# A two-layer transformer on one core: narrower key unit, 512-column value units, head weights behind the turn, forget-gate sums one unit later

## The diff under test

- **Key unit.** Unit 3 now has one block of 24 matmuls. ACT writes the swapped copy itself, in two more operations that move 64 partitions to the other 64. The forget-gate sums move behind unit 4, DVE's copy of them (`cumtok`) to its step k = 4 and the B bias to k = 6. Turn 0 now waits until both copies of the sums are out, since it uses the same banks.
- **Value units.** Two consecutive units now hold 512 columns, the first for the upper half of the 1024 inputs, the second for the lower. `to_halves` does 24 matmuls of 512 columns a unit, block 0 of the tokens into ps4, block 1 into ps5. ACT copies both out behind the second unit, block 0 as soon as its half is done (`val_ps`).
- **Head weights.** `sub_g` has one number a partition and is multiplied in where ACT and DVE split the turned tiles of turn 4. The factors of the left four heads are applied by DVE in one operation, those of the right four by ACT in four. Tile 0 waits for the left (`head_left`), tile 1 for the right (`src_rdy`). The squares of block 0 begin when four of its heads are in PSUM (`o_left`). The transposes of tiles 0 and 1 stand inside values 7, behind head 4.

```diff
-                    11: [("values", 6, 11), ("turn", 7, 0)]}]
+                    11: [("values", 6, 10), ("turn", 7, 0)]}]
...
-                    elif t == 4 or half == 1:
+                    elif half == 1:
                         pe.wait_ge(src_rdy, 2 * (t - 2) + tb + 1)
+                    elif t == 4:
+                        pe.wait_ge(head_left, tb + 1)
...
+            def to_halves(k, second, seen, i):
+
+                h, l = as_half(whi, k), as_half(wlo, k)
+                for tb in range(TB):
+                    if not second:
+                        pe.wait_ge(in_ev, seen + i - 1 + tb)
+                    t = slice(tb * P, tb * P + P)
+                    for n in range(4):
+                        kt = 4 * second + n
+                        r = three(ps[4 + tb][:, :], xth[:, kt, t], xtl[:, kt, t], h[:, n, :], l[:, n, :],
+                                  kt == 0, kt == KT - 1)
+                    if second and tb == 0:
+                        r.then_inc(val_ps, 1)
+                return r
...
-                    r = to_cols(k, 4 + i % 2, width) if width else to_rows(k, 4 + i % 2, 3 if k == K_IN_O else None)
+                    if width == 512:
+                        r = to_halves(k, i % 2, seen, i)
+                    elif width:
+                        r = to_cols(k, 4 + i % 2, width)
+                    else:
+                        r = to_rows(k, 4 + i % 2, 3 if k == K_IN_O else None, range(1 if k == 3 else 2))
                     r.then_inc(w_used, 1)
-                    if k == 3:
+                    if k == 4:
                         cumulate()
...
             def turn_probs(g):
                 n = TR_BEFORE[g]
+                if g == 0:
+                    pe.wait_ge(cumtok_rdy, 1)
+                    pe.wait_ge(cum_rdy, 1)
...
+                    if (g, h) == (6, 3):
+                        r.then_inc(o_left, 1)
+                    if (g, h) == (7, 4):
+                        turn(4, (0, 1), False)
...
-            project(0, [256] + 7 * [None] + [256, 256])
+            project(0, [256] + 7 * [None] + 2 * [512])
...
-            project(K_IN_O, 8 * [None] + 4 * [256])
+            project(K_IN_O, 8 * [None] + 4 * [512])
...
+            def evac_values(o, i, pair):
+
+                for tb in range(TB):
+                    if tb == 0:
+                        act.wait_ge(val_ps, pair + 1)
+                    else:
+                        act.wait_ge(w_used, i + 1)
+                    A(o[:, tb, :], ps[4 + tb][:, :], ACT.Copy).then_inc(in_ev, 1)
...
                 elif i == 3:
-                    r = A(ka[:, :, :], b, ACT.Copy)
+                    A(ka[:, 0, :], b[:, 0, :], ACT.Copy)
+                    A(ka[0:64, 1, :], b[64:128, 0, :], ACT.Copy)
+                    r = A(ka[64:128, 1, :], b[0:64, 0, :], ACT.Copy)
...
-                if k == 3:
+                if k == 4:
                     act.wait_ge(cum_ps, 2)
                     A(cum_t, ps[7][0:8, 0:TOK], ACT.Copy).then_inc(cum_rdy, 1)
...
                         root(tb, var[:, tb, :], P)
+                        act.wait_ge(fac_rdy, tb + 1)
+                        for h in range(4, 8):
+                            r = A(acc[:, tb, h * P:(h + 1) * P], heads_in_psum(tb)[h], ACT.Copy,
+                                  scale=std[:, tb, h:h + 1])
+                        r.then_inc(src_rdy, 1)
                         turned(4, (2 * tb, 2 * tb + 1))
...
                 if qblk == 0:
-                    dve.wait_ge(o_ps, VALUE_ORDER.index(6) + 1)
                     for half, bank in enumerate(OUT_BANKS[6]):
-                        r = dve.tensor_copy(spare[:, half * 512:(half + 1) * 512], ps[bank][:, :])
...
+                        if half == 0:
+                            dve.wait_ge(o_left, 1)
+                        else:
+                            dve.wait_ge(o_ps, VALUE_ORDER.index(6) + 1)
+                        link(dve.tensor_copy(spare[:, half * 512:(half + 1) * 512], ps[bank][:, :]))
...
-                for h, o in enumerate(heads_in_psum(qblk)):
-                    r = dve.scalar_tensor_tensor(out=acc[:, qblk, h * P:(h + 1) * P], in0=o,
-                                                 scalar=std[:, qblk, h:h + 1], in1=sub_g,
-                                                 op0=ALU.mult, op1=ALU.mult)
-                r.then_inc(src_rdy, 1)
...
+                dve.wait_ge(fac_rdy, qblk + 1)
+                dve.tensor_tensor(acc[:, qblk, 0:512].rearrange("p (h n) -> p h n", h=4),
+                                  ps[OUT_BANKS[6 + qblk][0]][:, :].rearrange("p (h n) -> p h n", h=4),
+                                  std[:, qblk, 0:4].unsqueeze(2).to_broadcast([P, 4, P]), ALU.mult).then_inc(head_left, 1)
...
-                if k == 5:
+                if k == 6:
                     dve.wait_ge(cum_in, 16)
```

More of the change, by code:

```diff
@@ L292, in trunk @@
         std_rdy = sem("std_ready")
+        o_left = sem("first_block_left_heads_in_psum")
+        fac_rdy = sem("head_factors_ready")
+        head_left = sem("left_heads_ready")
         sum_rdy = sem("branch_sum_ready")
@@ L572, in turned, with to_rows @@
                 pe.wait_ge(xtl_rdy, 4 * t + i + 1)
-            def to_rows(k, bank, t=None):
+            def to_rows(k, bank, t=None, blocks=range(2)):
                 h, l = as_cols(whi, k), as_cols(wlo, k)
-                for b in range(2):
+                for b in blocks:
                     for kt in range(KT):
@@ L696, in values @@
                     pe.wait_ge(s_max, 8 * len(GROUPS))
+                if g == 7:
+                    pe.wait_ge(in_ev, U_IN_E + U_IN_O)
                 for h in range(8):
@@ L1066, in turned @@
                       xth[:, 4 * half:4 * half + 4, tb * P:(tb + 1) * P],
-                      ps[bank][:, :].rearrange("p (k n) -> p k n", k=4), ACT.Copy).then_inc(xth_rdy, 1)
+                      ps[bank][:, :].rearrange("p (k n) -> p k n", k=4), ACT.Copy,
+                      scale=sub_g[:, 0:1] if t == 4 else 1.0).then_inc(xth_rdy, 1)
             chained = [0]
@@ L1364, in turned @@
                     dve.wait_ge(xth_rdy, 4 * t + i + 1)
-                    dve.tensor_tensor(xtl[part], ps[bank][:, :].rearrange("p (k n) -> p k n", k=4),
-                                      xth[part].bitcast(F32), ALU.subtract).then_inc(xtl_rdy, 1)
+                    plain = ps[bank][:, :].rearrange("p (k n) -> p k n", k=4)
+                    if t == 4:
+                        dve.scalar_tensor_tensor(out=xtl[part], in0=plain, scalar=sub_g[:, 0:1],
+                                                 in1=xth[part].bitcast(F32), op0=ALU.mult,
+                                                 op1=ALU.subtract).then_inc(xtl_rdy, 1)
+                    else:
+                        dve.tensor_tensor(xtl[part], plain, xth[part].bitcast(F32), ALU.subtract).then_inc(xtl_rdy, 1)
             def score_max(g):
@@ L1429, in head_norm @@
                 if qblk == 0:
[L1430 removed]
                     for half, bank in enumerate(OUT_BANKS[6]):
[L1432 to L1437 removed]
+                        if half == 0:
+                            dve.wait_ge(o_left, 1)
+                        else:
+                            dve.wait_ge(o_ps, VALUE_ORDER.index(6) + 1)
+                        link(dve.tensor_copy(spare[:, half * 512:(half + 1) * 512], ps[bank][:, :]))
+                        for h in range(4 * half, 4 * half + 4):
+                            r = dve.tensor_tensor_reduce(out=spare[:, (16 + h) * P:(17 + h) * P], in0=heads_in_psum(0)[h],
+                                                         in1=spare[:, h * P:(h + 1) * P], scale=1.0, scalar=0.0,
+                                                         op0=ALU.mult, op1=ALU.add, accum_out=var[:, 0, h:h + 1])
                     link(r)
@@ L1893, in col_units, with half_units @@
     return w.reshape(KT, P, n, 256).transpose(2, 1, 0, 3).reshape(n, P, UNIT)
+def half_units(w):
+    n = w.shape[1] // 512
+    return w.reshape(2, KT // 2, P, n, 512).transpose(3, 0, 2, 1, 4).reshape(2 * n, P, UNIT)
 def row_units(w):
```

64 lines of the change are left out of this document (33 added, 31 removed).

## What the kernel has to compute

```python
def forgetting_attention(q, k, v, log_f):
    cum = jnp.cumsum(log_f.astype(jnp.float32), axis=1).transpose(0, 2, 1)
    for blk in range(seq // Q_BLOCK):          # blocks of 128 queries
        s = jnp.einsum('bihd,bjhd->bhij', q[:, lo:hi], k[:, :hi]) * (dh ** -0.5)
        s = s + cum[:, :, lo:hi, None] - cum[:, :, None, :hi]
        ...                                    # causal mask, softmax, times v

def even_mixer(x, w_in, b_forget, sinks, w_out):
    h = jnp.dot(x, w_in)
    qa, ka, va, qb, kb, vb, fb = jnp.split(h, cuts, axis=-1)
    log_f = jax.nn.log_sigmoid((fb + b_forget).astype(jnp.float32))
    oa = sliding_window_sink_attention(qa, ka, va, sinks, alibi_slopes(A_HEADS))
    ob = forgetting_attention(qb, kb, vb, log_f)
    return jnp.dot(jnp.concatenate([oa, ob], axis=-1), w_out)

def odd_mixer(x, w_in, lq1, lk1, lq2, lk2, subln_g, w_out, lambda_init):
    q, k, v = jnp.split(jnp.dot(x, w_in), [C_QK, 2 * C_QK], axis=-1)
    ...
    o = differential_attention(q, k, v, lam, alibi_slopes(C_HEADS))
    o = o * lax.rsqrt(jnp.mean(jnp.square(o), axis=-1, keepdims=True) + RMS_EPS)
    o = (o * subln_g * (1.0 - lambda_init)).astype(x.dtype)      # subln_g: 128 weights, one for each value of a head
    return jnp.dot(o.reshape(bsz, seq, C_HEADS * 2 * HEAD_DIM), w_out)
```

## The kernel as it stood

| what | value |
| --- | --- |
| time, median of 3 runs | 1411.43 us (1410.89 to 1411.47) |
| time of the profiled execution | 1411.61 us |
| its span, first to last instruction | 1409.8 us |
| mean granted clock of TensorE | 0.997 of full |
| PE, DVE, ACT busy | 98%, 80%, 68% of the span |
| instructions | 19180 |

### One profiled run, no edit

How to read it: one execution, slowest core, us unless ns; L and a number is a source line. 1 busy time by engine, 2 the same in 40 slices (tenths; PEclk the granted TensorE clock), 3 DMA queues, 4 the chain that set the end, 5 groups by cost and what they waited for, 6 DMA issues and landing times.

```text
span 1409.8 us, 19180 instructions
## 1 busy us (share of the span) xinstructions
PE 1387.7 (98%) x7162; PEld 1173.5 (83%) x7162; DVE 1126.1 (80%) x1009; ACT 956.5 (68%) x880; POOL 38.9 (3%) x50
## 2 busy tenths in 40 slices
PE   9999999999999999999999999999999999999996
PEld 8998888889987888888888888888888888888874
DVE  4647655675668888888888888888888888889997
ACT  5645444455656777777777777777777777778774
POOL 1200000000002000000000000000000000000200
PEclk9999999999999999999999999999999999999998
DMA  9925555445157999999999999999999999999950
GB/s 369 349 81 212 188 197 189 179 150 182 58 209 288 424 421 421 422 422 388 371 387 372 367 395 370 369 403 372 377 376 404 374 364 391 374 374 367 389 245 32
DMA packets 64643, 444.85 MB, mean 316 GB/s; under 512 B 7416, under 2 KB 7440, under 8 KB 13008
## 3 DMA queue, kind: packets, MB, share of 16 engines
q1 hardware_dynamic: 59904, 425.75, 77.2%
q0 software_dynamic: 4544, 18.14, 3.5%
q10 hardware_dynamic: 144, 0.27, 0.1%
HBM read 431.54 MB, written 12.59 MB: 315 GB/s over the span
## 4 chain that ended last, share of the span: by engine, by line
PE 92%; DVE 5%; ACT 2%; issue 0%; DMA 0%; SPq 0%; DVEq 0%; ACTq 0%
PE ps L537 26%; PE ps L539 26%; PE ps L538 26%; PE ps L594 6%; PE ps L595 3%; PE ps L954 2%; DVE wlo L1349 1%; PE ps L657 1%; ACT whi L1050 1%; PE ps L713 1%; ACT biasb L1084 0%; PE ps L564 0%; PE ps L912 0%; DMA raw<-w_dense 0%; DVE x L1510 0%
## 5 line engine op out<-in xcount | busy, mean ns | idle before, releaser
L1349 DVE TENSOR_TENSOR wlo<-raw,whi 128x2048 fp32r<-128x2048 f32 x397 | 907.5, 2291 | 185.4 <-ACT whi L1050 184.1
L1050 ACT ACTIVATE whi<-raw 128x2048 fp32r<-128x2048 f32 x398 | 762.2, 1918 | 227.1 <-PE ps L539 223.5
L537 PE MATMUL ps<-whi,xt 128*128 128x512 f32 (+1 forms) x1144 | 441.4, 386 | 4.7 <-DVE wlo L1529 1.9
L539 PE MATMUL ps<-whi,xt 128*128 128x512 f32 (+1 forms) x1144 | 434.2, 380 | 0.0
L538 PE MATMUL ps<-wlo,xt 128*128 128x512 f32 (+1 forms) x1144 | 433.8, 379 | 0.0
L537 PEld LDWEIGHTS ps<-whi,xt 128*128 128x128 f32 x1144 | 215.3, 188 | 49.1 <-DVE wlo L1349 6.7
L539 PEld LDWEIGHTS ps<-whi,xt 128*128 128x128 f32 x1144 | 215.1, 188 | 41.4
L538 PEld LDWEIGHTS ps<-wlo,xt 128*128 128x128 f32 x1144 | 215.4, 188 | 38.3
L537 PE MATMUL ps<-whi,hth 128*128 128x512 f32 x464 | 181.7, 392 | 0.5 <-DVE wlo L1349 0.5
L539 PE MATMUL ps<-whi,htl 128*128 128x512 f32 x464 | 180.9, 390 | 0.0
L538 PE MATMUL ps<-wlo,hth 128*128 128x512 f32 x464 | 180.7, 389 | 0.0
(11 more groups left out here) (253 smaller groups left out, 835.8 us busy)
## 6 DMA issues: line engine op xcount, KB each, us to landing
raw<-w_moe SPq DMA_DIRECT2D x336, 1024.0 KB, 7.1
raw<-w_dense SPq DMA_DIRECT2D x62, 1024.0 KB, 4.8
x_slots<-hth POOLq DMA_DIRECT2D x16, 256.0 KB, 11.2
raw<-vec_rows POOLq DMA_DIRECT2D x4, 1024.0 KB, 7.3
y_rows<-work SPq DMA_DIRECT2D x8, 512.0 KB, 8.1
biasb<-x_slots POOLq DMA_DIRECT2D x7, 512.0 KB, 7.8
x<-x_in SPq DMA_DIRECT2D x2, 512.0 KB, 4.7
raw<-w_dense SPq DMA_DIRECT2D x2, 512.0 KB, 6.4
```

What stands on the lines that cost most here:

```text
L537: mm(o, lh, rh, start=start, stop=False)
L539: return mm(o, ll, rh, start=False, stop=stop)
L1050: A(unit(whi, j), raw[:, slot * UNIT:(slot + 1) * UNIT], ACT.Copy).then_inc(hi_rdy, 1)
L1349: dve.tensor_tensor(unit(wlo, j), raw[:, slot * UNIT:(slot + 1) * UNIT], unit(whi, j).bitcast(F32), ALU.subtract).then_inc(lo_rdy, 1)
```

## A guess before measuring

TensorE's instruction stream plus its few waits were taken as the bound. Terms -0.9 + 5.1 - 0.6 - 2.5 gave +1.1, with the clock's 2.1 +3.2 us: 1414.6 us by the median, range 1411.0 to 1416.2 (the forecast's own 1413.6 to 1415.9).

## Timing with the edit

The edit hardly moved the run time (+0.18%).

| kernel | median of the runs | lowest to highest | ratio to the kernel before, 95% interval |
| --- | --- | --- | --- |
| before | 1411.31 us (20 runs) | 1410.88 to 1411.67 | |
| changed | 1413.73 us (20 runs) | 1412.89 to 1415.58 | 1.0018 (1.0012 to 1.0024) |

The change costs 2.4 us, 0.18%. That is clear of the noise, since no run of the one kernel reaches into the range of the other, but it is just under the 0.2% that the prediction counts as no change. The forecast of 1414.6 is 0.9 us too high; the time lies in the forecast's own range, 0.1 us from its lower end. The spread has grown from 0.8 to 2.7 us.

A forecast was written before the change was run, and what follows sets the result against it.

The forecast's parts named there:

- 3, even value units: Even layer: two value units go from 48 matmuls of 256 columns to 24 of 512; 0.6 us gained.
- Step 2: Even layer: bias behind group 0's head output delays the third tile of group 1's transposes; 5.1 us lost.
- Rival (b): Even layer: the bias does not hold TensorE, so only the gains are left; 1407.4 us, chance 0.05.
- Step 5: TensorE's clock falls to half rate in the new 5.9 us wait; 2.1 us lost.
- Rival (a): TensorE's clock does not fall in the new wait, or comes back at once; +1.1 us, 1412.5 us, chance 0.37.
- Step 4: Odd layer: four wider value units (1.28 us) plus earlier head norm and transposes; together 2.5 us gained.
- Rival (c): Odd layer gives no more than its value units, 1.3 us; 1415.8 us, chance 0.10.
- Step 1: Even layer: narrower key unit and forget sums behind unit 4, with TensorE waiting for ACT's copy; 0.9 us gained.

The follow-up runs named there:

- E1: Changed kernel with the forget sums, their two copies and the B bias put back by one unit; 1406.55 us.
- E4: Kernel before with only the forget sums and the bias moved one unit later; 1418.59 us.
- E5: Changed kernel with 48 dummy matmuls in TensorE's wait between the second and third tile of group 1's transposes; 1411.60 us.
- E10: E8 with 8 dummy matmuls ahead of the forget sums, while TensorE waits for the logarithm; 1408.12 us.
- E7: E1 with the value units of 256 columns, as in the kernel before; 1407.55 us.
- E2: Changed kernel with only the B bias put back ahead of group 0's head output, the sums staying behind unit 4; 1409.12 us.
- E9: Changed kernel with 24 dummy matmuls at the start of TensorE's wait ahead of the third tile of group 1's transposes; 1412.94 us.
- E8: E1 with the odd layer's head norm as in the kernel before, without the head weights' change; 1409.84 us.

## Looking back

### Why the forecast came out as it did

Each term against the trace, as the start of the same step after minus before:

| step of the prediction | worked out | measured |
| --- | --- | --- |
| 1, key unit and sums, up to values 0 | -0.9 | -1.50 |
| 2, bias, values 0 to the third tile | +5.1 | +5.12 |
| 3, even value units | -0.6 | -0.53 |
| 4, odd layer | -2.5 | -2.52 |
| 5, clock | +2.1 | +2.24 |
| nothing foreseen: the dense SwiGLU | 0 | -0.41 |
| nothing foreseen: behind the odd layer's second transposes | 0 | -0.37 |
| sum | +3.2 | +2.0 |

The last sum is that of the two profiled executions (1413.66 - 1411.61 = 2.05); the medians differ by 2.4.

**Step 2 was right**, in place, order and size: 8.67 us from values 0 to the third tile were worked out, 8.65 measured. E1 and E4 show it from both sides. Rival (b), that the bias does not hold PE, falls with them.

**Step 5 was right.** The clock fell 4.1 us behind PE's last work and the loss is 2.24 us in the trace, 2.1 by E5. Rival (a), that the clock does not fall, gave 1412.5; none of the changed kernel's 20 runs came below 1412.89. What the rows showed at the program's end (a fall some 4 us behind PE's last work) and at its start (4.2 to 6.6 us of work at half rate) was found again in this pause: 4.1 us, and 5.0 us of work.

**Step 4 was right in sum, and its parts overlap.** Rival (c) gave the odd layer 1.3 us; it gave 2.5. DVE's norm starts 2.07 us behind values 6 (397.95 to 400.02; 2.2 worked out), its one product takes 0.69 us from 404.25, and from values 6 to the output projection it is 9.31 us, where 402.3 - 392.9 = 9.4 were worked out. E10 and E1 put the head weights at 1.6 us, E7 and the trace put the odd value units at some 0.4 in their presence. The traces show how they overlap: from the start of the odd projection to the second block's transposes it is 93.44 us in the kernel before, 1.1 less with the units alone (E10), 2.1 less with the head weights alone (E7), and 2.5 less, not 3.2, with both (E1). One sign was written down wrongly: the output projection was to start 2.2 us earlier "behind values 6", but that counts the units' 1.28 in, which lie ahead of values 6. By the prediction's own sum it is 10.43 - 9.4 = 1.0; 1.12 was measured.

**Step 1 was mis-sized.** It said that PE stands until ACT's copy of unit 2 ends, at 33.10. The copy ended at 32.57, and from the end of unit 3 to unit 4 it is 1.3 us (31.28 to 32.62; 1.19 as the profile counts idle time) and not 1.9. The half microsecond comes from ahead: ACT's split at 24.25 in the kernel before waits 0.68 us for a load, in the changed kernel it starts at 23.79 and waits for none, and DVE's forget-gate chain and the copy follow. (The last 0.07 us is on DVE: it scales the head weights in that chain, now 128x1 in 0.15 us where it was 128x128 in 0.23.) In the traces of all ten other runs with the narrow unit it starts between 23.58 and 24.01; in E4, with the wide one, at 24.30. Why the load lands earlier was not traced. And the step has one gain for the narrow unit and the sums' move together. By E1 the move has no part in it that the traces can tell: the gain is the narrow unit's alone.

**The dense SwiGLU's 0.4 us** is not the change's. From turn 2's second half to turn 3's, the kernel before takes 192.19 us (122.25 to 314.44), the changed kernel 191.78 (127.60 to 319.38), E1 191.78, E2 and E4 192.20: one or the other, with the same code in the changed kernel, E1 and E2. What decides between them stays open, and so does the 0.37 us behind the odd layer.

For the profiled execution the forecast was 1414.8, 1.1 us too high: 0.6 from step 1, 0.4 from this stretch, 0.4 from behind the odd layer, less 0.2 by which steps 3 and 5 came out higher. On the medians 0.9 is left.

**The chances.** By their own shares, slower comes to 0.36 + 0.10 = 0.46 and not 0.50. The result lies within 0.2%, but not by rival (a), for which most of that chance stood: the clock did fall, and 1.4 us that were not worked out (step 1's rest and the two stretches above) brought the sum down. Of these, the 0.8 of the two stretches are luck as far as is known.

### What to carry to other kernels

Before a step is moved later on an engine, write down what stands ahead of it there and what waits for it: here sixteen operations changed places with one that waits for PE, nothing on PE was gained, and 7 us were lost. Behind each long wait of PE, count the clock too, and look at the spread of the times: a fall that comes in some executions only shows there first. When a PE gap is known and its cause can't be moved, work that must be done anyway is the better filler (the sums inside unit 4), and dummy matmuls are the second best, and here they had to fill nearly the whole gap (E5) and not half of it (E9).

### What was not expected of the hardware

The prediction took a long pause as the condition for a fall of the clock. Three traces show more:

- E2: a pause of 3.54 us; PE went on at 62.06 at full rate and the clock fell at 62.7, 4.1 us behind the last work before the pause. E9: a pause of 3.19 us, PE went on at 64.23, and the clock fell near 65.4. The Trainium skill ("TensorE: Matmul & The Clock Gate", section "HAM oscillation — how this bites in real kernels") has the burst behind a long wait start at half rate. So it was in the changed kernel, behind 5.86 us. In E2 and E9 the first 0.6 and 1.1 us ran at full rate, and the fall came in the middle of work.
- E8: idle for 1.0 us only, then 1.5 us of small matmuls, then full work from 34.02; the clock fell near 34.6 and came back at 38.0. By E8's two groups the same code falls in some executions and not in others, and E10 shows that 8 dummy matmuls in the gap end it. E1 has the same pattern (0.93 us idle) and kept its clock in the profiled execution; its six times are within 0.7 us. Whether E8's wait, 0.07 us longer, makes the fall likelier, or six runs were too few to meet it, stays open.
- The way back took 5.0 us of work at half rate in the changed kernel (64.45 to 69.5), and 3.4 in E8 (34.6 to 38.0).
